# Attention as a part of the program of the middle stage

**Profile.** One profiled execution on the slowest core, in us unless ns is written; L12 is line 12 of the kernel. 1 busy time (PEld: TensorE's weight loads), 2 busy tenths in 40 slices (PEclk: granted clock), 3 DMA queues, 4 the chain that ended last, 5 costly groups with the idle time before them and its releaser, 6 DMA issues. The chain is left out here.

```text
span 2500.7 us, 43959 instructions
## 1 busy us (share of the span) xinstructions
PE 2346.1 (94%) x17558; PEld 1915.8 (77%) x17558; DVE 1536.7 (61%) x2159; ACT 650.3 (26%) x1252; POOL 498.6 (20%) x334
## 2 busy tenths in 40 slices
PE   7999998997989789999999999999959998999999
PEld 6888886775666578888887888888748787888887
DVE  7656467736777556555575564657557665665645
ACT  3101015524555511010023310102535552200001
POOL 3213031002222232121230221213111102222211
PEclk9999998998999889999999999999969999999999
DMA  4333332431101032333265233323341102333332
GB/s 138 101 93 93 100 99 86 139 99 57 34 25 27 3 101 84 109 88 105 76 199 133 77 110 93 101 84 106 94 114 40 40 1 79 90 101 88 106 88 72
DMA packets 377089, 217.21 MB, mean 87 GB/s; under 512 B 18880, under 2 KB 360832, under 8 KB 376928
## 3 DMA queue, kind: packets, MB, share of 16 engines
q1 hardware_dynamic: 366768, 196.70, 27.7%
q10 hardware_dynamic: 10160, 18.22, 2.1%
HBM read 199.00 MB, written 15.89 MB: 86 GB/s over the span
## 5 line engine op out<-in xcount | busy, mean ns | idle before, releaser
L171 PE MATMUL bank_b<-hhi_b,w_hi_b 128*128 128x512 f32 x872 | 345.4, 396 | 0.0
L173 PE MATMUL bank_b<-hhi_b,w_lo_b 128*128 128x512 f32 x872 | 339.7, 390 | 0.0
L172 PE MATMUL bank_b<-hlo_b,w_hi_b 128*128 128x512 f32 x872 | 339.7, 390 | 0.0
L164 DVE TENSOR_TENSOR w_lo_b<-w_raw,w_hi_b 128x1024 fp32r<-128x1024 f32 (+1 forms) x165 | 289.9, 1757 | 5.7
L171 PE MATMUL bank_a<-hhi_a,w_hi_a 128*128 128x512 f32 x480 | 188.7, 393 | 7.7 <-DVE hlo_a L558 7.7
L171 PEld LDWEIGHTS bank_b<-hhi_b,w_hi_b 128*128 128x128 f32 x872 | 164.0, 188 | 36.7 <-issue 3.2
L172 PEld LDWEIGHTS bank_b<-hlo_b,w_hi_b 128*128 128x128 f32 x872 | 164.0, 188 | 36.4 <-issue 2.9
L173 PEld LDWEIGHTS bank_b<-hhi_b,w_lo_b 128*128 128x128 f32 x872 | 163.9, 188 | 34.5
L172 PE MATMUL bank_a<-hlo_a,w_hi_a 128*128 128x512 f32 x480 | 188.0, 392 | 0.0
L173 PE MATMUL bank_a<-hhi_a,w_lo_a 128*128 128x512 f32 x480 | 187.7, 391 | 0.0
L164 DVE TENSOR_TENSOR w_lo_a<-w_raw,w_hi_a 128x1024 fp32r<-128x1024 f32 (+2 forms) x96 | 158.3, 1649 | 3.3
(11 more groups left out here) (375 smaller groups left out, 4894.6 us busy)
## 6 DMA issues: line engine op xcount, KB each, us to landing
w_raw<-in_ffn_w_gate_dram SPq DMA_DIRECT2D x88, 512.0 KB, 3.9
w_raw<-in_ffn_w_up_dram SPq DMA_DIRECT2D x88, 512.0 KB, 3.9
w_raw<-in_ffn_w_down_dram SPq DMA_DIRECT2D x64, 512.0 KB, 3.7
w_raw<-in_ffn_w_down_dram SPq DMA_DIRECT2D x32, 384.0 KB, 3.2
w_raw<-in_rw_w_rkv_dram SPq DMA_DIRECT2D x24, 512.0 KB, 3.7
w_raw<-in_kv_w_dram SPq DMA_DIRECT2D x12, 512.0 KB, 4.6
w_raw<-in_rw_w_o_dram SPq DMA_DIRECT2D x8, 512.0 KB, 5.0
w_raw<-in_nsa_w_q_dram SPq DMA_DIRECT2D x8, 512.0 KB, 3.8
```

The lines of the kernel that those rows point to most:

```text
L164: nc.vector.tensor_tensor(lo, raw, fp(hi), ALU.subtract).then_inc(s["w_ready"], 1)
L171: nc.tensor.matmul(out, whi, hi, start=first, stop=False)
L172: nc.tensor.matmul(out, whi, lo, start=False, stop=False)
L173: return nc.tensor.matmul(out, wlo, hi, start=False, stop=last)
```

**Timings so far.**

| | before |
|---|---|
| time, median of 3 runs | 2502.52 us |
| time of the profiled execution | 2502.55 us |
| its span | 2500.7 us |
| PE busy | 2346.1 us (94%) |
| DVE busy | 1536.7 us (61%) |
| ACT busy | 650.3 us (26%) |
| POOL busy | 498.6 us (20%) |
| mean granted clock of TensorE | 0.972 of full speed |

**Task.**

```python
def nsa_attention(h, shared, w_q, q_norm, w_o):          # second layer, x += nsa_attention(rmsnorm(x))
    k_cmp, v_cmp, k_sel, v_sel, k_win, v_win = shared      # computed once, after the first layer
    ...
    qg = h @ w_q                                           # (512 x 1024) @ (1024 x (1024 + 48))
    q = rmsnorm(qg[..., :H * dh].reshape(B, S, H, dh), q_norm)      # 16 heads of 64
    q_rot = rope(q, jnp.arange(S))
    gates = jax.nn.sigmoid(qg[..., H * dh:].reshape(B, S, H, 3))
    ...
        lc = jnp.einsum('bqghd,bngd->bqghn', qc, k_cmp) * scale     # 31 compressed keys, plain q
        p_cmp = masked_softmax(lc, ...)
        o_cmp = jnp.einsum('bqghn,bngd->bqghd', p_cmp, v_cmp)
        ...                                                # 8 blocks of 64, all are selected
        ls = jnp.einsum('bqghd,bqgkd->bqghk', qrc, kg) * scale      # rotated q, causal
        o_sel = jnp.einsum('bqghk,bqgkd->bqghd', masked_softmax(ls, ...), vg)
        ...
        lw = jnp.einsum('bqghd,bkgd->bqghk', qrc, kw) * scale       # window of 512, causal
        o_win = jnp.einsum('bqghk,bkgd->bqghd', masked_softmax(lw, ...), vw)
        return gc[..., 0:1] * o_cmp + gc[..., 1:2] * o_sel + gc[..., 2:3] * o_win
    ...
    return o @ w_o
```

**Modification.** The attention stage is no longer a block of its own: it is a class whose parts are called behind the query projection in the program of the middle stage. Rotated and plain queries and gate logits stay in on-chip memory; their HBM tensors, stores and loads are gone. The masks and the keys and values of group 0 are loaded behind the first gate and up weights of the second SwiGLU block of the stage, those of group 1 after the first unit of the query projection. VectorE splits the keys of group 0 behind unit 2 of the projection and its four heads behind units 5 and 7. The head sums of the last head pair and one swap of halves are put in the middle of the last unit, and the last normalisation, the last rotations, the gates' sigmoid and their placing between the first steps of attention. The sigmoid is now an exponential on ScalarE and an addition and a reciprocal on VectorE. Attention's tensors lie over memory of the stage that is free by then.

```diff
@@ -1565,9 +1569,16 @@
                                                  in1=self.rs[:, r % 2], op0=ALU.mult, op1=ALU.mult).then_inc(s["n"], 1)
 
     def rotate(self, dve, r):
+        self.rotate_swapped(dve, r)
+        self.rotate_sum(dve, r)
+
+    def rotate_swapped(self, dve, r):
         s, V = self.s, self.core.nc.vector
         dve.wait_ge(s["swapped"], r + 1)
         V.tensor_tensor(self.t2[:, r % 2], self.p_swap[r % len(self.p_swap)], self.sin[:], ALU.mult).then_inc(s["t2"], 1)
+
+    def rotate_sum(self, dve, r):
+        s, V = self.s, self.core.nc.vector
         dve.wait_ge(s["t2"], r + 1)
         dve.wait_ge(s["t1"], r + 1)
         if r >= self.slots:
...
@@ -1672,45 +1686,46 @@
             self.region.load(sp, self.base + u)
         self.load_consts(sp, ffn)
 
-    def vector(self, dve):
+    def vector(self, dve, attend):
         self.scale_gains(dve)
         self.norm.vector_rstd(dve)
         for u in range(len(self.units)):
+            if u == self.last:
+                self.normalize(dve, 6)
+                self.rotate(dve, 5)
             self.evict(dve, u)
             for r in self.normal_behind.get(u, []):
                 self.normalize(dve, r)
             self.region.split(dve, self.base + u + 4)
             for r in self.swaps_behind.get(u, []):
                 self.rotate(dve, r)
-        self.normalize(dve, 7)
-        self.rotate(dve, 6)
-        self.rotate(dve, 7)
+            if u == 2:
+                attend.place_masks(dve)
+                attend.split_keys(dve, self.core.nc.vector, 0)
+            if u in (5, 7):
+                attend.split_heads(dve, self.core.nc.vector, 0, [u - 5, u - 4])
 
     def tensor(self, pe):
         self.first_pair(pe)
         for u in range(2, len(self.units)):
-            self.unit(pe, u)
+            self.unit(pe, u, self.tensor_between if u == self.last else None)
             for r in self.sums_behind.get(u, []):
                 self.head_sums(pe, r)
             for r in self.swaps_behind.get(u, []):
                 self.swap_halves(pe, r)
         self.swap_halves(pe, 6)
-        self.swap_halves(pe, 7)
+
+    def tensor_between(self, pe):
+        self.head_sums(pe, 7)
+        self.swap_halves(pe, 5)
 
     def scalar(self, act):
         self.norm.scalar_root(act)
-        for u in range(len(self.units)):
-            if u < ND:
-                self.square(act, u)
-            else:
-                self.store_plain(act, u)
+        for u in range(ND):
+            self.square(act, u)
             for r in self.sums_behind.get(u, []):
                 self.rate(act, r)
-            for r in self.swaps_behind.get(u - 1, []):
-                self.store(act, r)
-        for r in range(5, ND):
-            self.store(act, r)
-        self.finish(act)
+        self.rate(act, 7)
 
 
...
@@ -1786,6 +1802,9 @@
 
     def sync_stored(self, sp):
         sp.wait_ge(self.c["cout"], 32)
+        sp.wait_ge(self.c["kept"], 64)
+        sp.wait_ge(self.s["stored"], 16 * len(self.rotated))
...
-def middle(core, tag, yhi, ylo, lora, w_o, ffn_a, gain_a, kv_out, kv_gain, ffn_b, gain_b, w_q, q_gain, q_out, gain_q, ahead):
+def middle(core, tag, yhi, ylo, lora, w_o, ffn_a, gain_a, kv_out, kv_gain, ffn_b, gain_b, w_q, q_gain, gain_q, ahead):
 
     with ExitStack() as ctx:
         row = lambda n, *shape: (n, [P, *shape], F32)
+        row_r = lambda n, *shape: (n, [P, *shape], F32R)
+        loads = lambda g: [row(f"kk{g}", 2, T), row(f"vv{g}", 2, NT, C), row(f"kc{g}", N_CMP), (f"vc{g}", [N_CMP, C], F32)]
         region = Region(core, ctx, tag,
                         wide=[[row(f"w1{n}", NL, CMP_HIDDEN) for n in range(2)], [row("qn", ND, T), row("qrot", ND, T)]],
                         narrow=[[row("kxt", 4, T), row("krot", 2, T), row("ktok", 2, T), row("kn", 2, T), row("kt1", 2, T),
-                                 row("kt2", 2, T), row("kblk", 2 * T)], [row("qxt", 4, T), row("qt1", 2, T), row("qt2", 2, T)]])
+                                 row("kt2", 2, T), row("kblk", 2 * T)], [row("qxt", 4, T), row("qt1", 2, T), row("qt2", 2, T)],
+                                [row("below", 8, T), row_r("q20", 4, T), *loads(1), row("gates", NT, 48)]],
+                        over_ring=[row_r("ohi", ND, T), row_r("olo", ND, T)],
+                        over_h=[row_r("q21", 4, T), row_r("khi1", 2, T), row_r("klo1", 2, T), row("probs", 2, 2, T), row("pt", 2, 2, T)])
         small, spare = lora["wa"][:].rearrange("p a t -> p (a t)"), lora["lg"][:].rearrange("p a t -> p (a t)")
-        swap = spare[:, 0:P]
+        over_src = [row_r("khi0", 2, T), row_r("klo0", 2, T), *loads(0), row("causal", P), row("cmp_neg", NT, N_CMP), row("has_block", 1),
+                    ("ident16", [P, P], mybir.dt.bfloat16), ("causal16", [P, P], mybir.dt.bfloat16)]
         add = Add(region, f"{tag}_o", yhi, ylo, w_o)
         one_ = Ffn(region, f"{tag}_f", *ffn_a)
-        shared = SharedKv(region, f"{tag}_kv", **kv_out, small=small, spare=spare)
+        shared = SharedKv(region, f"{tag}_kv", **kv_out, small=small, spare=spare, over_src=over_src)
         two = Ffn(region, f"{tag}_g", *ffn_b)
-        heads = Queries(region, f"{tag}_q", w_q, q_gain, **q_out, swap=swap)
...
@@ -2153,41 +2179,57 @@
         @block.tensor
         def _(pe):
             pe.sem_inc(region.ring["w_free"], SLOTS)
+            attend.credit(pe, *ATTENTION_CREDITS["pe"])
             add.tensor(pe)
             one_.tensor(pe)
             shared.tensor(pe)
             two.tensor(pe, between=shared.tensor_end)
             heads.tensor(pe)
+            attend.tensor(pe)
 
         @block.sync
         def _(sp):
             add.sync(sp)
             one_.sync(sp)
             shared.sync(sp, one_, add)
-            two.sync(sp, between=shared.sync_end)
+
+            def between(sp):
+                shared.sync_end(sp)
+                shared.sync_stored(sp)
+                attend.load_masks(sp)
+                attend.load(sp, 0)
+
+            two.sync(sp, between=between)
             heads.sync(sp, two)
-            shared.sync_stored(sp)
+            sp.wait_ge(region.ring["w_free"], done(heads.base))
+            attend.load(sp, 1)
             sp.wait_ge(region.ring["w_ready"], done(len(region.units) - 1))
             load_ahead(sp, core, ahead)
+            attend.load(sp, 2)
+            attend.load(sp, 3)
 
         @block.vector
         def _(dve):
             dve.sem_inc(region.ring["w_ready"], SLOTS)
             for stage in (add, one_, two):
                 stage.credit(dve)
+            attend.credit(dve, *ATTENTION_CREDITS["dve"])
             add.vector(dve)
             one_.vector(dve)
             shared.vector(dve, two.norm)
             two.vector(dve)
-            heads.vector(dve)
+            heads.vector(dve, attend)
+            attend.vector(dve)
 
         @block.scalar
         def _(act):
+            attend.credit(act, *ATTENTION_CREDITS["act"])
             add.scalar(act)
             one_.scalar(act)
             shared.scalar(act, two.norm)
             two.scalar(act)
             heads.scalar(act)
+            attend.scalar(act)
 
         @block.gpsimd
         def _(pool):
@@ -2196,13 +2238,15 @@
             shared.gpsimd(pool)
             two.gpsimd(pool)
             heads.gpsimd(pool)
+            attend.gpsimd(pool)
     close_stage(core, region.owned)
+    return attend.yhi, attend.ylo
 
...
 def closing(core, tag, yhi, ylo, w_o, weights, gain, out):
 
     with ExitStack() as ctx:
-        region = Region(core, ctx, tag)
+        region = Region(core, ctx, tag, kept=[P, 2 * ND, T])
         add = Add(region, f"{tag}_o", yhi, ylo, w_o)
...
+class Attend:
+
+
+    def __init__(self, region, tag, heads, shared, small, osb):
+        assert U % 4 == 0
+        self.region, self.core, self.nc, self.heads, self.bank = region, region.core, region.core.nc, heads, region.bank
+        self.s = region.signals(tag, list(ATTENTION_EVENTS) + ATTENTION_SEMS)
+        self.k_rot, self.v_tok, self.k_cmp, self.v_cmp = shared.k_rot, shared.v_tok, shared.k_cmp, shared.v_cmp
+        self.yhi, self.ylo = region.over_ring
+        q21, khi1, klo1, self.probs, self.pt = region.over_h
+        khi0, klo0, kk0, vv0, kc0, vc0, self.causal, self.cmp_neg, self.has_block, self.ident16, self.causal16 = shared.over_src
+        _, q20, kk1, vv1, kc1, vc1, self.gates = region.narrow[2]
+        self.q2, self.khi, self.klo, self.kk, self.vv, self.kc, self.vc = \
+            (q20, q21), (khi0, khi1), (klo0, klo1), (kk0, kk1), (vv0, vv1), (kc0, kc1), (vc0, vc1)
+        self.glog = heads.xt[0:48, heads.last % 4]
+        at, n = [0], NT * N_CMP
+        def take(count):
+            at[0] += count
+            return small[:, at[0] - count:at[0]]
+        self.masked = take(2 * n).rearrange("p (a t n) -> p a t n", a=2, t=NT)
+        self.nmax = take(2 * NT).rearrange("p (a t) -> p a t", a=2)
```

(193 more changed lines are left out.)

482 lines of the change are left out of this document (167 added, 315 removed).

**Outcome.** The kernel needs nearly the same time, 0.43% less.

| | before | after |
|---|---|---|
| time, median of 20 runs each | 2502.85 us (2500.13 to 2505.41) | 2496.36 us (2480.73 to 2500.41) |
| ratio, with its 95% interval | | 0.9957 (0.9946 to 0.9968) |
| time of the profiled execution | 2502.55 us | 2489.91 us |
| its span | 2500.7 us | 2488.1 us |
| mean granted clock of TensorE | 0.972 | 0.974 |

The kernel became 0.43% faster by the ratio of the means (10.8 us) and 6.5 us faster by the medians, where 30.5 us were forecast. Its runs lie up to 20 us apart, those of the kernel before 5 us; nine of the twenty took 2480.7 to 2491.1 us and eleven 2496.2 to 2500.4 us, so the median stands in the slower group.

What follows compares the result with a forecast made beforehand. PE was taken to set the pace where the change acts. Step 2 starting 31.0 us earlier, plus about 1.5 us from full clock, less about 2 for rotations and splits, gave 30.5 us: 2472 us, range 2465 to 2480.

Steps and rivals of the forecast that it cites:

- The removed chain: Between projection and attention: a 27.3 us stretch with 3.58 us of PE work, mostly a 20.4 us wait, removed.
- The entry: Attention's first steps: step 2's transposes start some 11 us behind the projection, 31.0 us earlier, with the reciprocal near 3.4 us.
- The loads and splits within the projection: In the query projection: the loads moved there should fit in its ring's slack; no time given.
- The clock "should stay full": First 17.7 us of attention, at clock 0.50 before: full clock instead, 56 matmuls near 7 us of PE work.
- A fall in the entry: Attention's first steps: the clock falls there, costing 3 to 6 us; called smaller and likelier than the strongest opposing case.
- Steady attention stays as it is: Attention after its entry: unchanged; first steps at full clock give about 1.5 us, remaining rotations and splits cost about 2.
- The seam between attention's two bodies stays: Between attention's two bodies: unchanged, where the clock had fallen to 0.69 with 8.30 of 10 us busy.
- The wait at the start of the closing stage stays at 5.3 us: Closing stage, behind attention: PE's wait of 5.3 us remains as before.
- The end of the projection: Query projection: its last matmul ended at about 1809.5 us before; step 2's forecast start of 1820.5 counts some 11 us behind it.
- The rival: Attention, theory B of the experiments: the clock falls because the 27 us rest ahead is gone, whatever the gaps; no chance given.

Runs made afterwards that it cites:

- the second trace of the changed kernel: The changed kernel run again with no edit, for a second trace: 2488.0 us, ratio 0.9949; the profiled execution took 2487.2 us.

**Why the prediction missed: the gap closed, the clock did not stay.**

The kernel won 6 to 11 us where 30.5 were forecast. The main cause: GpSimd rounds and splits keys and queries for later head groups, and with the queries' loads gone these splits start at other steps of attention, where VectorE has no slack. With the splits put back to their old steps and nothing else changed the kernel took 2478.4 us, against 2488.0 us for the changed kernel and 2502.5 us for the kernel before on the same chip: 9.6 of the 16.0 us that were missing there. The traces show the way of it: a coefficients' product of 0.15 us lasts 2.25 us beside GpSimd's subtraction, PE waits 1.26 us, and behind that wait TensorE's clock is at 1.2 instead of 2.4 GHz for 17 us. With only the second of the three splits put back these 17 us were gone from the trace too.

That VectorE waits there is what the Trainium skill, SBUF — State Buffer, section Who interferes with whom, states of a VectorE instruction with two inputs in SBUF beside a GpSimd instruction that reads SBUF: the second to start is blocked until the first ends. The trace agrees: the product ends at 1889.19 us (1886.94 + 2.25), the subtraction at 1889.18 (1886.82 + 2.36).

Point by point:

- **The removed chain** (stores, end of the block and loads between projection and attention, 27.3 us that were to vanish): right. The gap between projection and attention fell from 27.4 to 0.8 us.
- **The entry** (attention's first steps; step 2's transposes 11 us behind the projection, held by the gates' reciprocal of about 3.4 us): right in mechanism, short in size. The reciprocal took 3.35 us, PE waited 3.1 us for it, and the transposes came after 13.2 us, since the clock fell right behind that wait. The forecast counted 31.0 us won up to there; 28.9 were, counted from the projection's end.
- **The loads and splits within the projection** (fit in the slack): right. PE's busy time from 1200 to 1800 us is 594.65 us in both traces.
- **The clock "should stay full"**: wrong. A fall in the entry, for 3 to 6 us, was named as likely, and came, with some 7 us at half clock; the long one, 17 us, began 68 us later.
- **Steady attention stays as it is**, but for 1.5 us won by the clock in its first steps and 2 us lost to moved rotations and splits: the step that failed. The same 1658 matmuls took 238.3 us instead of 228.0, 10.3 us lost. By the mean clocks, 0.93 and 0.97, the stretch spent some 33 instead of 14 us at half clock, which is worth about 10 us (an estimate from these figures). The forecast looked for changes in what attention's engines do and not in when GpSimd's work falls among VectorE's. With the splits at their old steps the stretch took 229.8 us.
- **The seam between attention's two bodies stays**: not in every trace. The clock was at its half level for 10 us there before, and for 10 us in three and 14 us in four of the seven traces with the change, whatever the splits; why is open.
- **The wait at the start of the closing stage stays at 5.3 us**: wrong, 7.7 us in every trace with the change. VectorE's idle time before its first split of the closing stage grew from 1.96 to 4.38 us. The block that ends there now owns the middle stage's semaphores too and clears them at its end; that this is the cost was only argued.
- **The end of the projection** (1809.5 us, unchanged): 4.7 us later in the first trace, between 0.6 and 2.7 us later in the six others. Two parts are in all seven traces: PE waits 13.65 instead of 12.91 us at the start of the middle stage, and from there to the projection's end it takes 1.5 to 2.2 us longer, 1.7 of them for the head sums and the swap of halves that once ran behind the last unit and now stand inside it. The remaining 1.9 us of the first trace arose ahead of the middle stage, where nothing was changed, so by chance; in the six others that part lay between 1.7 us earlier and 0.1 us later.

For the kernel with the splits back at their old steps the sum closes: 2.0 us later at the projection's end, 29.2 us won from there to step 2, 1.8 lost to the end of attention, 2.3 at the start of the closing stage, 0.4 won behind it, together the 23.5 us between the two spans. Against the 30.5 us forecast that leaves misses of 2.0 (projection), 1.8 (entry), 1.3 (attention) and 2.3 us (closing stage), and 0.4 us the other way.

The rival was that the clock falls in attention because PE's rest of 27 us ahead of it is gone. It fell: with the splits at their old steps the rest is missing as well, and the clock from step 2 to the end of attention is 0.97, as before the change.

Two things stay open. The median of the changed kernel's 20 runs, 2496.4 us, is 6 to 9 us above both traced executions, and its slower runs have a mean clock of 0.970; where they lose it no trace shows. With all three splits back at their old steps none of five runs was of that kind, with only the second one back three of six still took 2489 to 2492 us, so the first and third seem to have a share, which no trace shows. And the length of PE's wait alone does not decide whether the clock falls. The wait of 1.05 us before step 24's transposes passed at full clock in every trace, and so did one of 1.11 us in the second body with the splits at their old steps; one of 1.26 us (1.01 in the second trace of the changed kernel), two steps behind step 24, was followed by 17 us at half clock. A wait of 0.6 us in the entry was followed by 3 us at half clock in two of the seven traces with the change and by none in the five others.

**What to carry to other kernels.**

Taking transfers out of a chain moves all that waited for them, also work off the critical path: list what else starts at the landing, on which engine, and which instruction of the critical engines it will stand beside. A helper engine's work that was placed by the length of a load should be tied to a step of the pipeline, by a wait; here such waits for three splits were worth 9.6 us and took the spread of the runs from 12.5 to 1.6 us. Where PE leans on VectorE step by step, an edit that shortens one wait can move the gap to a step where it costs more: look at the next two steps before counting the gain.

**What the runs showed of the hardware.**

- A 128x2 product on VectorE with both inputs in SBUF took 2.25 us, 15 times its 0.15 us, beside a GpSimd subtraction of 128x1024; the row maxima behind it, read from PSUM, kept their 1.27 us beside GpSimd's next cast and subtraction.
- The two rotation sums on VectorE, 128x512 each, took 2.65 us together beside GpSimd's split and 1.28 us without it.
- With the splits at their old steps and the gates' reciprocal behind the transposition the clock stayed at its 1.2 GHz level for 24 us, though PE was busy for 10.00 of 10 us from 1830 and 9.89 of 10 us from 1840 us. The Trainium skill, TensorE: Matmul & The Clock Gate, Part 1, says that "the default state is throttled, and activity releases the throttle". The trace agrees in that the clock came back while PE worked on; here that was 24 us behind the fall.
- 3.6 us won in the entry (step 2 at 9.6 instead of 13.2 us behind the projection) gave nothing by itself: with only the gates' reciprocal moved the kernel took 2492.4 us against 2488.0 us, and PE waited 3.9 us one step on.
